# Weight loads, norms, turns and bulk loads moved to other steps of an eight-core encoder kernel

## The edit

Weight strip 2 of WinX and all strips of WinX and WG behind it are issued after the third turn of block 0 (before, only strip 0 was issued at once and the others after the third load of x). For blocks 3 to 5 the three norms stand in steps 17 to 19 of block 3 (and the same with 8 and 16 added), where they stood in steps 18 to 20, and the turns in steps 18 to 20, where they stood in 20 to 22. Norms and turns of blocks 1 and 2 and of blocks 6 to 10 keep their steps. Up to step 47 SyncE issues a turn ahead of a load of x in the same step. The jobs are loaded in steps 5, 7 and 9 and these plus multiples of 8, up to step 49, where one was loaded every third step from 3 to 54; each multiply stands three steps behind its load. The pieces of WinG and WoutA are issued in step 8 and then in steps 14, 15, 16 and these plus multiples of 8, up to 48, where they stood in every second step from 12 to 42. Seven small VectorE operations on constants, with the wait for six small transfers ahead of them, move from step 2 to step 17.

```diff
@@ -40,17 +40,21 @@
 S_PRO, S_IT = 94, {95: 0, 97: 1, 100: 2}
 
 
-SSQ_AT, ROOT_AT, NORM_AT, TURN_AT, XSL_AT = {}, {}, {}, {}, {}
+SSQ_AT, ROOT_AT, RECIP_AT, NORM_AT, TURN_AT, XSL_AT = {}, {}, {}, {}, {}, {}
 for _k in range(1, NBLK):
     _r = {1: 3, 2: 10}.get(_k, 8 * (_k - 1))
-    _n = 1 if _k < 3 else 2
     ROOT_AT[_r] = _k
+    RECIP_AT[_r + 1] = _k
+    _lite = _k <= FULL0
     for _i in range(3):
         SSQ_AT[_r - 2 + _i] = 3 * _k + _i
-        NORM_AT[_r + _n + _i] = 3 * _k + _i
-        TURN_AT[_r + (_n if _k < 3 else 4) + _i] = 3 * _k + _i
+        NORM_AT[_r + _i + (1 if _lite else 2)] = 3 * _k + _i
+        TURN_AT[_r + _i + (1 if _k < 3 else 2 if _lite else 4)] = 3 * _k + _i
         if _k + 1 < NBLK:
-            XSL_AT[_r + (_n if _k < 3 else 3) + _i] = 3 * (_k + 1) + _i
+            XSL_AT[_r + _i + (1 if _k < 3 else 3)] = 3 * (_k + 1) + _i
+JOB_LOAD = [_s for _s in range(5, 56) if _s % 8 in (5, 7, 1)][:NJOB]
+JOB_MUL = [_s + 3 for _s in JOB_LOAD]
+PIECE_AT = [_s for _s in range(8, 56) if _s % 8 in (6, 7, 0)][:16]
 
 
 def width(k):
@@ -367,12 +371,14 @@
 
         for s in range(NSTEP):
             k, c = divmod(s, 8)
+            if s in TURN_AT and s < 8 * FULL0 + 8:
+                turn_x(TURN_AT[s])
             if s in XSL_AT:
                 load_xs(XSL_AT[s])
-            if s in TURN_AT:
+            if s in TURN_AT and s >= 8 * FULL0 + 8:
                 turn_x(TURN_AT[s])
-            if s % 3 == 0 and 3 <= s < 3 + 3 * NJOB:
-                load_job(s // 3 - 1)
+            if s in JOB_LOAD:
+                load_job(JOB_LOAD.index(s))
             if s == 3 + 3 * NJOB:
                 load_xr(0)
                 load_xr(1)
@@ -994,8 +1000,8 @@
                 e.tensor_copy(HC[:, j % NCH:j % NCH + 1], TI[:, j % NTI, W - 1:W]).then_inc(s_hc, 1)
             if live:
                 tap(2)
-            if s % 3 == 2 and 5 <= s < 5 + 3 * NJOB:
-                jb = (s - 5) // 3
+            if s in JOB_MUL:
+                jb = JOB_MUL.index(s)
                 e.wait_ge(s_bst[jb % 2], 16 * (jb // 2 + 1))
                 if jb < 2:
                     h = 4 * jb
@@ -1015,8 +1021,8 @@
                     e.wait_ge(s_xrl[m % 2], 16 * (m // 2 + 1))
                 e.tensor_tensor(XR[m % 2][0:n, f * 512:(f + 1) * 512], XR[m % 2][0:n, f * 512:(f + 1) * 512],
                                 PW[0:n, :], ALU.add)._wait_ge(s_wo, 2 * m + f + 1).then_inc(s_x1, 1)
-            if s - 1 in ROOT_AT:
-                recip3(ROOT_AT[s - 1])
+            if s in RECIP_AT:
+                recip3(RECIP_AT[s])
             j = s - K_GATE
             if 0 <= j < NG:
                 n = width(j // 8)
@@ -1033,7 +1039,7 @@
                                        ALU.mult)._wait_ge(s_tg, jj + 1).then_inc(s_sg, 1)
             if live:
                 tap(3)
-            if s == 2:
+            if s == 17:
                 e.wait_ge(s_const, 16 * NCONST)
                 setup(e.tensor_tensor(sm[:, 0:64], GK[:, :], GQ8[:, :], ALU.mult))
                 setup(e.tensor_scalar(TMPS[:, :], sm[:, 0:64], -1.0, None, ALU.mult))
@@ -1062,8 +1068,9 @@
         load_wx(0)
         e.wait_ge(s_xsl[2], 16)
         load_wx(1)
+        e.wait_ge(s_xnt[2], 16)
+        load_wx(2)
         load_wg(0)
-        load_wx(2)
         load_wx(3)
         load_wg(1)
         load_wx(4)
@@ -1139,13 +1146,14 @@
                 e.tensor_tensor(EAB[:, q, 8 * h8:8 * h8 + 8, :], EAB[:, q, 8 * h8:8 * h8 + 8, :],
                                 DISTM[:, 256 + 128 * q:384 + 128 * q].unsqueeze(1).to_broadcast([128, 8, 128]),
                                 ALU.mult)._wait_ge(s_eab, h8 + 1).then_inc(s_eabd, 1)
-            if 12 <= s < 28 and s % 2 == 0:
-                st = (s - 12) // 2
+            piece = PIECE_AT.index(s) if s in PIECE_AT else -1
+            if 0 <= piece < NCH:
+                st = piece
                 e.dma_start(out=WinG[:, st, :, :].rearrange("p c n -> p (c n)"), in_=w_in_a[8 + st]).then_inc(s_wgb[st], 16)
-            if s == 28:
+            if piece == NCH:
                 e.wait_ge(s_eabd, 4)
-            if 28 <= s < 44 and s % 2 == 0:
-                kc = (s - 28) // 2
+            if piece >= NCH:
+                kc = piece - NCH
                 e.dma_start(out=WoutA[:, kc, :], in_=w_out_a[kc * 128:(kc + 1) * 128, :]).then_inc(s_wouta, 16)
             ht = half_tile(s)
             if ht is not None and 3 * (ht[0] - FULL0) + ht[1] == NV - 3 and ht[2] == 1:
```

## The computation

```python
def a_layer(x, conv_hist, h0, norm_g, w_in, conv_w, conv_b, wa, ba, wx, bx, lam, w_out):
    u = rms_norm(x, norm_g) @ w_in                    # (T, 1024) @ (1024, 2048)
    xb, gate = u[..., :D_RNN], u[..., D_RNN:]
    xc, conv_new = causal_conv(xb, conv_hist, conv_w, conv_b)      # 4 taps
    h, h_last = rglru(xc, h0, wa, ba, wx, bx, lam)    # gates r and i by two matmuls, then a scan over time
    y = (h * jax.nn.silu(gate)) @ w_out
    return x + y, conv_new, h_last
# then shared_kv: k, v from x @ w_kv with a norm
# layer B: x + (attention(q, k, v) * silu(gate)) @ w_out_b, q and gate from rms_norm(x) @ w_in_b
```

## Where the time went without the edit

| | us |
|---|---|
| time, median of 3 runs | 853.64 (852.77 to 853.84) |
| the profiled execution's own time | 851.06 |
| span of its slowest core (core 1) | 850.0 |
| spans of the eight cores | 839.5 to 850.0 |
| TensorE busy | 607.2 |
| VectorE busy | 612.4 |
| ScalarE busy | 547.7 |
| GpSimd busy | 449.6 |

### One profiled run, no edit

The page is one execution under the profiler, slowest core; times in us unless marked ns, Lnnn a source line. Parts: engine busy times, 40 slices in busy tenths (PEclk is TensorE's granted clock), DMA queues, the critical chain, the costliest instruction groups (busy, mean ns, idle before and its releaser), DMA issues.

```text
span 850.0 us, 13748 instructions; the slowest of 8 cores (839.5 to 850.0 us)
## 1 busy us (share of the span) xinstructions
PE 607.2 (71%) x3781; PEld 323.5 (38%) x3781; DVE 612.4 (72%) x1187; ACT 547.7 (64%) x824; POOL 449.6 (53%) x439
## 2 busy tenths in 40 slices
PE   1354645765558699999896608767889898898764
PEld 0122222332224355555553303334445454555432
DVE  4184869799698999999976513438886787687743
ACT  3186868778679788887866343445667665765530
POOL 3023768586577777777656400234555555455451
PEclk9996779778679999999998958979999999999967
DMA  8933366383733527261412433686456655743231
GB/s 159 194 96 95 78 146 157 66 211 78 158 88 100 150 80 211 101 170 51 125 75 76 168 95 84 149 140 110 106 131 111 132 95 130 137 106 94 62 71 40
DMA packets 124371, 98.36 MB, mean 116 GB/s; under 512 B 102672, under 2 KB 104488, under 8 KB 124297
## 3 DMA queue, kind: packets, MB, share of 16 engines
q1 hardware_dynamic: 119225, 88.05, 41.3%
q0 software_dynamic: 5072, 9.44, 7.6%
HBM read 64.28 MB, written 18.19 MB: 97 GB/s over the span
## 4 chain that ended last, share of the span: by engine, by line
issue 21%; DVE 20%; PE 16%; ACT 15%; DMA 14%; POOL 7%; SPq 6%; DVEq 1%; ACTq 0%; POOLq 0%
DMA XNT<-XNK 5%; PE PW L562 4%; DVE TI L965 4%; PE XP L533 3%; SPq L262 3%; DMA X<-x1d 2%; DVE XNK L807 2%; POOL PTT L1092 2%; DVE TI L986 2%; ACT PE L668 2%; DMA QNT<-QN 2%; POOL TI L1134 2%; PE P L455 2%; DVE SS L901 2%; PE P L462 2%
## 5 line engine op out<-in xcount | busy, mean ns | idle before, releaser
L1092 POOL TENSOR_TENSOR PTT<-PE,EAB 128x1024 bf16<-128x1024 f32 x68 | 145.2, 2137 | 145.9 <-ACT PE L668 145.9
L965 DVE SCALAR_TENSOR_TENSOR TI<-XP,PVT,TI 128x384 f32<-128x384 f32 (+1 forms) x264 | 153.3, 597 | 64.8 <-ACT TI L729 62.9
L533 PE MATMUL XP<-XNT,WinX 128*128 128x387 bf16 (+1 forms) x704 | 153.1, 370 | 52.9 <-DMA XNT<-XNK 51.8
L668 ACT ACTIVATE PE<-PS,MNEG 128x1024 f32<-128x1024 f32 x68 | 75.2, 1105 | 87.5 <-PE PS L435 87.5
L455 PE MATMUL P<-WinB,X1T 128*128 128x512 bf16 x544 | 127.2, 383 | 5.8 <-DVE X L887 5.8
L533 PEld LDWEIGHTS XP<-XNT,WinX 128*128 128x128 bf16 x704 | 76.5, 110 | 116.9 <-issue 83.3
L1134 POOL TENSOR_TENSOR TI<-A,TI 128x384 f32<-128x384 f32 (+1 forms) x88 | 94.0, 1068 | 42.6 <-ACT A L759 42.6
L986 DVE TENSOR_TENSOR_SCAN TI<-LA,HC,TI 128x384 f32<-128x384 f32 (+1 forms) x88 | 94.6, 1075 | 10.7 <-POOL TI L1134 10.6
L729 ACT ACTIVATE TI<-XP,PVT 128x384 f32<-128x384 f32 (+1 forms) x88 | 58.3, 663 | 66.4 <-PE XP L533 53.1
L577 PE MATMUL GR<-XCb,WG 128*128 128x384 bf16 (+1 forms) x176 | 48.5, 362 | 62.5 <-ACT LA L752 33.3
L1124 POOL TENSOR_TENSOR A<-LA 128x384 f32<-128x384 f32 (+1 forms) x88 | 91.6, 1041 | 0.0
(11 more groups left out here) (136 smaller groups left out, 1063.1 us busy)
## 6 DMA issues: line engine op xcount, KB each, us to landing
XS<-xt SPq DMA_DIRECT2D x32, 512.0 KB, 4.2
x1d<-XR SPq DMA_DIRECT2D x18, 512.0 KB, 2.7
X<-x1d SPq DMA_DIRECT2D x18, 512.0 KB, 4.5
XR<-xt SPq DMA_DIRECT2D x17, 512.0 KB, 3.4
BST<-w_in_b SPq DMA_DIRECT2D x16, 512.0 KB, 6.0
yp<-X SPq DMA_DIRECT2D x16, 512.0 KB, 2.9
WinX<-w_in_a POOLq DMA_DIRECT2D x8, 256.0 KB, 10.8
WinG<-w_in_a POOLq DMA_DIRECT2D x8, 256.0 KB, 4.1
```

Source lines behind the costliest of these rows:

```text
L533: ins = e.matmul(XP[s % NXP][:, 0:n + 3], WinX[:, c, kc, :], XNT[k % 2][:, kc, X0 - 3:X0 + n], start=(kc == 0), stop=(kc == NCH - 1))
L668: e.activation(PX[st % 2][:, :], PS[:, :], AF.Exp, bias=MNEG[:, 0:1])._wait_ge(s_sc, g + 1).then_inc(s_exp, 1)
L965: e.scalar_tensor_tensor(TI[:, s % NTI, 0:n], XP[s % NXP][:, t:t + n], PVT[:, 8 * t + c:8 * t + c + 1], TI[:, s % NTI, 0:n], ALU.mult, ALU ...
L1092: e.tensor_tensor(PTT[st % 2][:, :].rearrange("p (b j q) -> p b j q", b=2, j=4), PX[st % 2][:, :].rearrange("p (b j q) -> p b j q", b=2, j=4),
```

## Expected

In layer A's first 230 us TensorE waits for turned tiles, with DMA engines bounding the start and VectorE's idle time limiting later gains; 14 + 8 + 2 = 24 us, from 853.6 to about 830 us, 817 to 842 in 8 of 10.

## Measured

Change in run time: -3.1%.

The changed kernel took 828.69 us (median), the kernel before 853.74 us in the same runs. The ratio is 0.9694, with a 95% interval from 0.9669 to 0.9719: it is faster by about 25 us. The granted clock of TensorE is no part of it: the mean clocks of the eight cores were 0.899 to 0.909 before and are 0.895 to 0.910 now. One run of each kernel in which a die had a lower granted clock is left out of the ratio.

A forecast was written before the change was run, and what follows sets the result against it.

The forecast's parts named there:

- 14 us at the start: Start and block 0: with third turn and small-transfer wait eased, block 1 begins near 55 instead of 69.4 us.
- 8 in blocks 2 to 4: Earlier norms and turns for blocks 3 to 5 remove most of three TensorE waits; 8 us taken.
- 2 from quicker turns of blocks 1 and 2: Blocks 1 and 2: quicker turns give perhaps 2 us more.
- The third turn, held 13.00 us in its issue: Start: with strips behind the turns, this issue shrinks to about a microsecond and TensorE starts near 23 us.
- some 5 MB in 30 us: Block 0: strips 2 to 7 and gate weights still to move at 169 GB/s, so steps partly wait.
- The wait of 13.60 us for small transfers: Step 2: VectorE's wait on the chain goes, counted within the 14 us gained by block 1.
- Work that was moved was priced at nothing: Constants' VectorE operations, moved from step 2 to 17: claimed to cost the same there.
- the 13.8 in which VectorE was idle: Blocks 3 to 5: VectorE's idle time, 13.8 us, is all that earlier norms and turns can gain.
- Nothing would be given back later: Blocks from 6 on and layer B keep their pace, so the gain stays.
- The strongest case against: Late strips hold block 0; bursts slow every block's turns by 2 us: near 858 us; chance of slower 0.04.

## Looking back

### Why the prediction was right in its total and wrong in its parts

The main cause of the gain is that the turns of blocks 3 to 5 are issued a step or more sooner, right behind their norms and ahead of the loads of x and the jobs. With that part alone taken back (norms, turns and order of issue), the kernel took 845.5 us against 828.7, and its ratio to the kernel before was 0.9907 against 0.9694: about 18 of the 26 us that the ratio gives. TensorE then stood 4.0, 3.3 and 3.7 us ahead of blocks 3, 4 and 5, each time until about 0.35 us behind the landing of the last turn; in the changed kernel it has no such wait. The earlier steps alone taken back cost 7 us, the order of issue alone 2 us, which is within the noise. With the strips alone taken back it took 835.1 us, with the spacing of the bulk loads alone 832.7, with the constants alone 826.4. In costs by ratio these are 18, 7, 7 and 0 us, 32 in all. They overlap, since each part gives slack that hides some of what another one costs.

The prediction was 830 us, from 14 us at the start, 8 in blocks 2 to 4 and 2 from quicker turns of blocks 1 and 2. The time was 828.7, and the range held it. Term by term:

- **The third turn, held 13.00 us in its issue, would go out at once, and TensorE would start near 23 us.** Right, and a little better: the three turns were issued in 6.70 us instead of 17.70, TensorE started at 18.8 us, and the first operation on its result moved from 38.0 to 22.4 us (mean of eight cores).
- **Of that and of the wait for constants 14 us would be left at block 1.** This step failed: 7.5 us were left as the mean of the eight cores (10.5 us between the two cores whose profiles are shown, where TensorE began block 1 at 69.4 and 58.9 us). The prediction named the reason, strips that come late, and put it too low. The DMA engines were 0.83 busy up to 21.6 us and 0.92 busy in the 40.1 us that followed, the strip on the chain, the last but one, took 23.17 us from issue to landing, and TensorE waited 10.9 us for strips. Block 0 grew from 33.0 to 41.1 us; with the strips alone issued early again it took 32.5. The forecast of some 5 MB in 30 us was near the time by luck. The profile counts the ten transfers at 256 KB each, 2.6 MB, and from 18.5 to 46.0 us, 27.5 us, it counts 164 GB/s, 4.5 MB, because three loads of x and the small transfers went beside them.
- **The wait of 13.60 us for small transfers would be a gain when gone.** This failed too. With it put back VectorE stood for 10.74 us, but the kernel took 826.4 us against 828.7. Block 0, which waits for strips anyway, lost only 3.6 us, and the seven operations, moved to block 2, cost 2.3 us there, where VectorE was busy for 34.68 of 36.50 us. Work that was moved was priced at nothing; it went from a stretch with idle time into one without.
- **Blocks 2 to 4 would give 8 us of the 13.8 in which VectorE was idle.** The mechanism was right and the size too small: they went from 110.1 to 99.0 us, 11.1 us, and that with the 2.3 us of the constants paid. From 100 to 240 us TensorE had stood 19.3 us for turns in four places, and now in none. With norms, turns and order taken back they took 112.4 us, so this part is worth 13.4 us there with the other parts in place. VectorE ended up busy for 31.38 of 31.80 and 33.70 of 33.70 us in blocks 3 and 4; it is what bounds them now. The prediction took a discount of two fifths on the bound, and hardly any was due.
- **Quicker turns of blocks 1 and 2 would give 2 us.** Too small: block 1 alone went from 43.9 to 38.7 us. The turns for block 2 took 4.0 to 7.9 us from issue to landing before and 3.0 to 3.1 after; with the bulk loads spaced evenly again they took up to 7.4 us, TensorE stood 3.7 us ahead of block 2, and block 1 took 42.5. Most of these 5.2 us are thus the spacing of the bulk loads, which the prediction treated as an aid to the turns of later blocks.
- **Nothing would be given back later.** Right: blocks 5 to 9 took 192.2 us before and 192.9 after.

So 7.5 + 5.2 + 11.1 - 0.7 gives the lead of 23.1 us at the start of block 10, against 24 forecast. The start was overrated by 6.5 us and the blocks behind it underrated by 6.3; the total was right because these two cancelled, and that was luck.

The strongest case against (strips hold block 0, bursts of bulk loads slow every turn) came true in its first half only. The bursts did not slow the turns: from 100 to 240 us they took 6.8 us in the median before and 3.1 after, and 4.2 with the bulk loads spaced evenly again. What did slow a turn is a load of x ahead of it in the same queue: put back there, it made the turns of block 1 4.8 to 5.0 us long, where they take 3.0 to 3.1 with the turn first. The Trainium skill, "DMA: Bandwidth & Descriptors", section "Queues, rings and completion order", says that each DMA engine consumes the descriptors of one such queue in ring order. These numbers agree with it.

Left open: the part with norms, turns and order was not tried alone on the kernel before, so its 18 us are what it is worth with the other parts in place. In the kernel without that part the trace puts the waits of TensorE ahead of blocks 4 and 5 down to VectorE. The program wants of VectorE only taps that had ended some 5 us before, and the last turns landed at 179.25 and 215.5 us, with TensorE beginning at 179.60 and 215.84; so the late turns were the releasers there too.

### What to carry to other kernels

Where a small transfer feeds the next stage, issue it right behind the operation that makes its data, ahead of every bulk load in the same queue, and then look whether bulk loads of the stretch can wait until it has landed; both matter most where the schedule has no step of slack. Price the start of a kernel by the bytes that must land before its last step, not by when the first operation begins: half of a lead of 15.6 us was taken back by strips that came later. And give work that is moved its price in the new place, by how idle its engine is there.

### What the runs showed of the hardware

The gain could perhaps have been larger, for VectorE's scans became longer: 94.6 us in 88 before, 102.4 after, with the same median of 1.007 us. The changed kernel has eight scans over 1.3 us from 60 to 420 us, five of them 2.9 to 3.2 us long; the kernel before has six, none over 2.7. VectorE and GpSimd of the changed kernel, 163.2 to 170 us:

```profile
163.24 1.01 DVE L992 TENSOR_TENSOR_SCAN TI<-LA,HC,TI 128x384 f32<-128x384 f32 x1
163.30 1.57 POOL L1131 TENSOR_TENSOR A<-LA 128x384 f32<-128x384 f32 x1
...
165.77 0.59 POOL L1152 DMA_DIRECT2D WinG<-w_in_a  x1
166.37 0.52 POOL L1116 CAST XCb<-TI 128x384 bf16<-128x384 f32 x1
166.48 2.97 DVE L992 TENSOR_TENSOR_SCAN TI<-LA,HC,TI 128x384 f32<-128x384 f32 x1
166.84 0.83 POOL L1131 TENSOR_TENSOR A<-LA 128x384 f32<-128x384 f32 x1
167.63 0.99 POOL L1141 TENSOR_TENSOR TI<-A,TI 128x384 f32<-128x384 f32 x1
```

The first scan begins 0.06 us ahead of GpSimd's square and takes 1.01 us; the square takes 1.57. The second begins 0.11 us behind a cast of GpSimd that a piece's issue (0.59 us) had delayed; now the square takes 0.83 us and the scan 2.97. It ends 0.83 us behind the end of the third of GpSimd's operations in a row. The scan at 200.22 us, 3.15 us long, ends 0.83 us behind such an operation too (201.55 + 0.99). Whoever comes first holds up the other, and VectorE, which bounds these blocks, can lose 2 us for 0.1. This is read from the traces; no run tested it. The Trainium skill, "SBUF — State Buffer", section "SBUF: two separate sides", says that a port pair shared by the two engines goes to the one that starts first for its whole instruction, and that the other blocks fully; for a VectorE operation with two inputs in SBUF, as this scan has, this holds against a GpSimd operation that reads SBUF. The first pair of rows agrees; in the second the scan sat through three instructions of GpSimd, not one.
